# Feeding the first projection with x by channels, and applying the norm's factor at the drains

## The edit

The host hands x over transposed (channels by tokens). It is loaded in eight slices of 128 channels, with the first two weight chunks between them. ScalarE scales each slice by the norm's gain into the high part and squares it; VectorE makes the low part; GpSimd adds up the squares. The products of c_f follow slice by slice on the not yet normalised x. A matmul with ones sums the squares over channels, ScalarE turns them into the factor `rsx`, and each drain multiplies by it, now on VectorE; the tiles with tokens on partitions take it as a column (`rs_xcol`). ScalarE then adds the bias (or applies its function) in a further pass, the stage `z`. ScalarE and VectorE split all weight chunks. c_q is loaded as two chunks and its tiles lie in banks of their own. In wo_b the identity matmuls are gone: x is loaded into `xT` before, and VectorE adds the bank to it.

```diff
-        for s in (("x_norm", 0), ("x_norm", 1), ("x", 0), ("x_norm", 2), ("x_norm", 3), ("x", 1), ("x", 2), ("x", 3)):
...
+        stage("x", 0)
+        stage("w_first", 0)
+        begin("c_f", 0, 1)
+        for k in range(1, 5):
+            stage("x", k)
+            begin("c_f", 0, k + 1)
+        stage("w_first", 1)
+        for k in range(5, KD):
+            stage("x", k)
+            begin("c_f", 0, k + 1)
+            begin("c_f", 1, (1, 3, 5)[k - 5])
+        stage("w_first", 2)
+        stage("x_rs")
+        stage("w_first", 3)
+        begin("c_f", 1, KD)
+        begin("c_q", 0, KD)
         in_tile("c_f", 0, "c_f0")
+        stage("w_first", 4)
         in_tile("c_f", 1, "c_f1")
-        in_tile("c_q", 0, "c_q")
-        in_tile("c_q", 1, "c_q")
+        for p in range(2):
+            stage("z", "c_f", p)
+        stage("params")
+        begin("c_q", 1, KD)
+        in_tile("c_q", 0, "c_q0")
+        stage("x_col")
+        in_tile("c_q", 1, "c_q1")
+        for p in range(2):
+            stage("z", "c_q", p)
         stage("hg_begin")
...
+            sp.dma_start(xin[:, 0, :], x_k[:, 0, :]).then_inc(x_in[0], 16)
+            sp.dma_start(par[:, 0:KD], par_d[:, 0:KD]).then_inc(gmix_in, 16)
+            weights_in(0)
+            for k in range(1, KD):
+                sp.dma_start(xin[:, k, :], x_k[:, k, :]).then_inc(x_in[k], 16)
+                if k == 3:
+                    weights_in(1)
...
+                if name == "wo_b1":
+
+                    sp.wait_ge(tile_done, upto(("yb", 1)))
+                    sp.wait_ge(yb_n, 1)
+                    for i in range(2):
+                        sp.dma_start(xT[:, 4 * i:4 * i + 4, :], x_k[:, 4 * i:4 * i + 4, :]).then_inc(x_back_in[i], 16)
...
-            for c, (name, parts, n) in enumerate(chunks[:FIRST]):
-                pool.wait_ge(raw_in[c % 2], landed[c])
-                pool.tensor_scalar(whi[c % 3][:, 0:n], raw[c % 2][:, 0:n], 1.0, 0.0, ALU.mult, ALU.add).then_inc(first_hi, 1)
...
+            for k in range(1, KD):
+                pool.wait_ge(x_sq, k + 1)
+                if k >= 2:
+                    pool.wait_ge(x_sum, k - 1)
+                pool.tensor_tensor(xsq[:, 0, :], xsq[:, 0, :], xsq[:, k, :], ALU.add).then_inc(x_sum, 1)
...
-            keep_warm(15, x_bank(NB - 1, 1))
+            keep_warm(14, bank[5])
...
-                        mm = pe.transpose(out[:, j * P:j * P + P], htok[:, b, (4 * half + j) * P:(4 * half + j + 1) * P], ident)
-                    mm.then_inc(x_mm, 1)
-                    if half == 1 and b < NB - 1:
-                        keep_warm((6, 4, 2)[b], x_bank(NB - 1, 1))
-                    elif half == 1:
-                        pe.wait_ge(h_lo, 1)
-                        keep_warm(10, x_bank(0, 0))
...
+                    pe.matmul(bank[4][:], cc("ones"), xsq[:, 0, :], start=True, stop=True).then_inc(x_ss, 1)
...
-                elif kind == "wo_b":
-
-                    j = s[1]
-                    if j == 0:
-                        pe.wait_ge(xres_in, 16)
-                    for b in range(NB):
-                        mm = pe.matmul(at_ring(s)[:, b * P:b * P + P], xres[:, b, j * P:j * P + P], ident, start=False, stop=(b == NB - 1))
-                    mm.then_inc(tile_done, 1)
...
+                    A(hH[:, k, :], xin[:, k, :], ACT.Identity, scale=pc("g_mix", k)).then_inc(x_hi, 1)
+                    A(xsq[:, k, :], xin[:, k, :], ACT.Square).then_inc(x_sq, 1)
...
+                    STT(hL[:, k, :], xin[:, k, :], pc("g_mix", k), hH[:, k, :].bitcast(F32), ALU.mult, ALU.subtract).then_inc(x_lo, 1)
...
+                elif kind in ("b_qk", "c_g", "b_o", "a_q", "a_k"):
+
+                    i = s[1]
+                    dve.wait_ge(tile_done, upto(s))
+                    to = {"b_qk": bqk[:, i % 4, 3:T + 3], "c_g": cg[:, i % 2, :], "b_o": bo[:, i % 2, :], "a_q": qT[:, i, :], "a_k": kT[:, i, :]}[kind]
+                    TT(to, at_ring(s)[:], rsx[:], ALU.mult).then_inc(bank_free(s), 1)
...
+                elif kind == "wo_b":
+                    j = s[1]
+                    if j % 4 == 0:
+                        dve.wait_ge(x_back_in[j // 4], 16)
+                    dve.wait_ge(tile_done, upto(s))
+                    TT(xT[:, j, :], xT[:, j, :], at_ring(s)[:], ALU.add).then_inc(bank_free(s), 1)
```

More of the change, by code:

```diff
@@ L53 @@
 PCOL = {}
-for _name, _n in [("g_ffn", 8), ("g_in2", 8), ("g_out", 8), ("b_aq", 4), ("b_ak", 4), ("b_bqk", 4),
+for _name, _n in [("g_mix", 8), ("g_ffn", 8), ("g_in2", 8), ("g_out", 8), ("b_aq", 4), ("b_ak", 4), ("b_bqk", 4),
                   ("b_bo", 2), ("b_cq", 2), ("b_cf", 2), ("b_cg", 2), ("g_cq2", 3), ("g_ckv", 2), ("lb", 2),
@@ L371, in stage @@
             order.append(s)
-        POOL_GAIN = (1, 2)
-        for s in (("x_norm", 0), ("x_norm", 1), ("x", 0), ("x_norm", 2), ("x_norm", 3), ("x", 1), ("x", 2), ("x", 3)):
[L376 to L381, removed]
         def in_chunk(name, at):
@@ L387, in two_blocks @@
             chunk(f"c_f{i}", k_in[:, :, OFF_CF + P * i:OFF_CF + P * i + P])
-        in_chunk("c_q", OFF_CQ)
+        for i in range(2):
+            chunk(f"c_q{i}", k_in[:, :, OFF_CQ + P * i:OFF_CQ + P * i + P])
         chunk("gates", w_gate_d)
@@ L727, in two_blocks @@
         planned, order = order, []
-        due = {last_use[c - FIRST]: c for c in range(FIRST, len(chunks))}
+        by_hand = {s[1] for s in planned if s[0] == "w_first"}
+        due = {last_use[c - FIRST]: c for c in range(FIRST, len(chunks)) if c not in by_hand}
         late = []
@@ L736, in two_blocks @@
                 order.append(late.pop(0))
+                continue
+            if s[0] == "w_first":
+                order += [("w_hi", s[1]), ("w_lo", s[1])]
                 continue
@@ L755, in wait_split @@
         def wait_split(engine, c):
[L757 to L760, removed]
+            engine.wait_ge(w_lo_done, c + 1)
+        z_at = {}
+        for s in order:
+            if s[0] == "z":
+                z_at[s[1:]] = len(z_at) + 1
+            elif s[0] in ("gates", "b_qk", "c_g", "b_o", "a_q", "a_k"):
+                z_at[s] = len(z_at) + 1
         def upto(name):
@@ L772, in drains @@
             return tile_at[name] // 2 + 1
+        EARLY = {("c_q", i): bank[2 + i] for i in range(2)}
         def at_ring(name):
-            return ring[tile_at[name] % 2]
+            return EARLY.get(name, ring[tile_at[name] % 2])
         def v3(ap, b):
@@ L816, in _, with weights_in @@
         def _(sp):
-            x_b = x_d.rearrange("(b p) d -> p b d", p=P)
-            for b in range(NB):
[L819 to L831, removed]
+            x_k = xt_d.rearrange("(k p) t -> p k t", p=P)
+            def weights_in(c):
+                name, parts, n = chunks[c]
                 for at, nk, w, sources in parts:
@@ L837, in _ @@
                         col += src.shape[2]
-                if c == 1:
-                    sp.dma_start(par[:], par_d).then_inc(par_in, 16)
-                    sp.dma_start(con[:, P + 1:], con_d[:, P + 1:]).then_inc(con_rest_in, 16)
+            sp.dma_start(xin[:, 0, :], x_k[:, 0, :]).then_inc(x_in[0], 16)
[5 more added lines that the diff above has]
+                    weights_in(1)
+            sp.dma_start(con[:, 0:2 * P + 1], con_d[:, 0:2 * P + 1]).then_inc(con_in, 16)
+            sp.dma_start(par[:, KD:], par_d[:, KD:]).then_inc(par_in, 16)
+            for c, (name, parts, n) in enumerate(chunks):
+                if c >= 2:
+                    wait_split(sp, c - 2)
+                    weights_in(c)
+                if c == 2:
+                    sp.dma_start(con[:, 2 * P + 1:], con_d[:, 2 * P + 1:]).then_inc(rest_in, 16)
                     for i, (at, w) in enumerate(((OFF_AV, 512), (OFF_BV, 256), (OFF_CI, 256))):
                         to = (0, 512, 768)[i]
-                        sp.dma_start(bias_t[:, to:to + w], b_in_d[at:at + w].partition_broadcast(P)).then_inc(bias_in, 16)
-                    sp.dma_start(lamv[:].rearrange("p a b -> p (a b)"), lam_d.partition_broadcast(P)).then_inc(lam_in, 16)
+                        sp.dma_start(bias_t[:, to:to + w], b_in_d[at:at + w].partition_broadcast(P)).then_inc(rest_in, 16)
+                    sp.dma_start(lamv[:].rearrange("p a b -> p (a b)"), lam_d.partition_broadcast(P)).then_inc(rest_in, 16)
+                if name == "wo_b1":
+                    sp.wait_ge(tile_done, upto(("yb", 1)))
+                    sp.wait_ge(yb_n, 1)
+                    for i in range(2):
+                        sp.dma_start(xT[:, 4 * i:4 * i + 4, :], x_k[:, 4 * i:4 * i + 4, :]).then_inc(x_back_in[i], 16)
                 if name == "gate3":
@@ L892, in open_bank @@
                 n = tile_at[name]
-                if n >= 2:
+                if n >= 2 and name not in EARLY:
                     pe.wait_ge(ring_free[n % 2], n // 2)
-                return ring[n % 2]
+                return at_ring(name)
```

(164 more changed lines are left out.)

79 lines of the change are left out of this document (28 added, 51 removed).

## The program it belongs to

```python
def _rms(x, g):
    xf = x.astype(jnp.float32)
    y = xf * lax.rsqrt(jnp.mean(xf * xf, axis=-1, keepdims=True) + EPS)
    return (y * g.astype(jnp.float32)).astype(x.dtype)

def _mixer(h, ...):
    z = h @ w_in + b_in
    (a_q, a_k, a_v, a_f, b_qk, b_v, b_i, b_f, b_o, c_q, c_f, c_i, c_g) = _split_cols(z)
    ...  # fox attention (a), mLSTM (b), HGRN2 (c)
    return y @ w_out

def first_block(x, ...):
    h = _rms(x, norm_mix_g[l])
    x = x + _mixer(h, lb_all[l], w_in[l], b_in[l], ...)
    h = _rms(x, norm_ffn_g[l])
    x = x + _conv_glu(h, w_up[l], ffn_conv_w[l], ffn_conv_b[l], w_down[l])
    return x
```

## The kernel as it stood

| what | value |
|---|---|
| median of 3 runs | 1191.05 us |
| profiled execution, its own time | 1191.25 us |
| span of that profile | 1189.5 us |
| PE (TensorE matmul) busy | 1148.9 us, 97% |
| PEld (weight load, beside PE) busy | 923.9 us, 78% |
| DVE (VectorE) busy | 704.3 us, 59% |
| ACT (ScalarE) busy | 434.2 us, 37% |
| POOL (GpSimd) busy | 19.8 us, 2% |
| bytes moved by DMA | 96.48 MB |

### One profiled run, no edit

How to read it: one execution, slowest core, us unless ns; L and a number is a source line. 1 busy time by engine, 2 the same in 40 slices (tenths; PEclk the granted TensorE clock), 3 DMA queues, 4 the chain that set the end, 5 groups by cost and what they waited for, 6 DMA issues and landing times. The chain is left out here.

```text
span 1189.5 us, 14812 instructions
## 1 busy us (share of the span) xinstructions
PE 1148.9 (97%) x6045; PEld 923.9 (78%) x6045; DVE 704.3 (59%) x1007; ACT 434.2 (37%) x692; POOL 19.8 (2%) x12
## 2 busy tenths in 40 slices
PE   7999999998999999999999999999989999999997
PEld 4876776787788888888788888788866775888897
DVE  6487665565556888784478755554448536444421
ACT  4513334343334322321232234553346533322323
POOL 6000000000000000000000000000000000000000
PEclk8999999998999999999999999999999999999999
DMA  7431113112102323322332134332211331023301
GB/s 221 142 105 62 48 38 135 42 36 71 36 1 71 116 74 104 98 79 81 114 125 87 51 89 133 102 106 80 68 36 36 106 103 39 30 78 107 124 1 71
DMA packets 102482, 96.48 MB, mean 81 GB/s; under 512 B 5520, under 2 KB 97808, under 8 KB 102416
## 3 DMA queue, kind: packets, MB, share of 16 engines
q1 hardware_dynamic: 102416, 95.55, 25.2%
HBM read 93.44 MB, written 2.10 MB: 80 GB/s over the span
## 5 line engine op out<-in xcount | busy, mean ns | idle before, releaser
L886 PE MATMUL ring<-act_hi,w_hi 128*128 128x512 f32 x856 | 342.9, 401 | 3.3 <-DVE dq L2147 1.9
L888 PE MATMUL ring<-act_hi,w_lo 128*128 128x512 f32 x856 | 334.6, 391 | 0.0
L887 PE MATMUL ring<-act_lo,w_hi 128*128 128x512 f32 x856 | 334.5, 391 | 0.0
L1374 ACT ACTIVATE w_hi<-w_raw 128x2048 fp32r<-128x2048 f32 (+3 forms) x87 | 155.7, 1789 | 261.2 <-PE ring L888 239.4
L886 PEld LDWEIGHTS ring<-act_hi,w_hi 128*128 128x128 f32 x856 | 161.5, 189 | 49.5 <-issue 13.1
L1707 DVE TENSOR_TENSOR w_lo<-w_raw,w_hi 128x2048 fp32r<-128x2048 f32 (+3 forms) x87 | 185.2, 2129 | 10.3 <-ACT w_hi L1374 9.9
L887 PEld LDWEIGHTS ring<-act_lo,w_hi 128*128 128x128 f32 x856 | 161.5, 189 | 33.9 <-issue 2.2
L888 PEld LDWEIGHTS ring<-act_hi,w_lo 128*128 128x128 f32 x856 | 161.2, 188 | 34.1
L886 PE MATMUL ring<-hidH,w_hi 128*128 128x512 f32 x176 | 68.6, 390 | 0.9 <-DVE w_lo L1707 0.9
L887 PE MATMUL ring<-hidL,w_hi 128*128 128x512 f32 x176 | 68.6, 390 | 0.0
L888 PE MATMUL ring<-hidH,w_lo 128*128 128x512 f32 x176 | 68.6, 390 | 0.0
(11 more groups left out here) (331 smaller groups left out, 1679.5 us busy)
## 6 DMA issues: line engine op xcount, KB each, us to landing
w_raw<-in_w_in SPq DMA_DIRECT2D x33, 1024.0 KB, 5.1
w_raw<-in_w_up SPq DMA_DIRECT2D x22, 1024.0 KB, 5.0
w_raw<-in_w_out SPq DMA_DIRECT2D x8, 1024.0 KB, 5.0
w_raw<-in_w_down SPq DMA_DIRECT2D x8, 768.0 KB, 4.9
w_raw<-in_w_down SPq DMA_DIRECT2D x8, 640.0 KB, 4.5
xtok<-in_x SPq DMA_DIRECT2D x4, 512.0 KB, 7.8
xres<-in_x SPq DMA_DIRECT2D x1, 2048.0 KB, 8.9
w_raw<-in_w_pd SPq DMA_DIRECT2D x4, 512.0 KB, 3.4
```

The lines of the kernel that those rows point to most:

```text
L886: pe.matmul(out, ah, bh, start=(first and n == 0), stop=False)
L887: pe.matmul(out, ah, bl, start=False, stop=False)
L888: mm = pe.matmul(out, al, bh, start=False, stop=(last and n == len(pairs) - 1))
L1374: return act.activation(out, src, func, **more)
```

## Expected

The prediction took TensorE to bound the kernel nearly everywhere except the start, where it waits for x. Sum: 1191 - 14 (start) - 6 (residual) + 4 (drains on VectorE) = 1175 us, range 1167 to 1184 us.

## Measured

About level: a run takes 0.36% less time than it did.

The changed kernel takes 1188.36 us (median of 7 runs, 1186.49 to 1189.2) against 1192.93 us (7 runs, 1190.8 to 1194.01): ratio 0.9964, 95% interval 0.9952 to 0.9975. It is faster by 4.6 us where 16 were forecast, and lies above the range.

A forecast was written before the change was run, and what follows sets the result against it.

The forecast's parts named there:

- 14 us gained by the earlier start: Start of the kernel: products begin slice by slice, so the four c_f and c_q tiles end 14 us earlier.
- TensorE bounds the kernel: Nearly everywhere but the start: TensorE is busy 207.53 of 210 us from 47 to 257 us, 103.78 of 108 after.
- the first product moves to about 8 us: Start of the kernel: the first real product, at 25.05 us before, starts at about 8 us.
- the c_f and c_q tiles end near 33 instead of 47 us: Start: 96 products, paced by landing, ScalarE's two passes per slice and VectorE, end near 33 us, 14 us gained.
- VectorE beside GpSimd as a pace: Start: VectorE runs beside GpSimd's sums and helps pace the products; a 128x1024 scaling beside GpSimd took 2.75 us.
- the residual's removal gains 6 of 8 us: Residual's return through TensorE: 8 matmuls, about 1.0 us per tile, go for eight tiles; 6 of 8 us counted.
- 4 us given back by 21 drains on VectorE: Input projection: 21 drains of 0.69 us move from ScalarE to VectorE; late products and norms give back 4 us.

## Looking back

### Why the prediction was wrong

The step that failed is the largest term of the sum, 14 us gained by the earlier start: it brought 5.9 us. The main cause is that VectorE's splits, which now pace the first products, run beside GpSimd's additions of the squares and take about twice their time. Without these seven additions, otherwise unchanged, the kernel took 1181.85 us instead of 1188.36 (on another occasion; the kernel before differed by 0.3 us between the two), and the first product of c_q moved from 29.27 to 23.75 us.

- *Right: TensorE bounds the kernel, and the first product moves to about 8 us.* It stood at 8.67 us, before at 25.05.
- *Wrong: the c_f and c_q tiles end near 33 instead of 47 us.* They end near 41 us; the drain of the last one moved from 47.23 to 41.34 us, and in three more profiles with this start the lead there is 6.2 to 6.4 us. The prediction had named VectorE beside GpSimd as a pace, with a row of 2.75 us for a scaling in that company, but did not work it out slice by slice. A slice's low part took 0.75 us before GpSimd began and came every 1.70 us beside it, a weight chunk's 2.30 instead of 1.23, so that the last slice was split at 21.6 us; without the additions it was at 16.9 us. The Trainium skill, "SBUF — State Buffer", section "Who interferes with whom", says that a VectorE instruction with two inputs in SBUF contends with a GpSimd instruction that reads SBUF; the trace agrees, at a factor of about 2. The trace of the kernel before had held a row of such a price: one operation of VectorE on two tiles took 1.28 us alone and 2.05 beside GpSimd.

```profile
8.06 1.28 DVE L1726 SCALAR_TENSOR_TENSOR htok<-xtok,small,gmix 128x1024 f32<-128x1024 f32 x1 [6.94 <-DMA gmix<-in_g_mix]
...
18.61 2.05 DVE L1726 SCALAR_TENSOR_TENSOR htok<-xtok,small,gmix 128x1024 f32<-128x1024 f32 x1
```

- *Missed: TensorE's clock after the waits.* Having waited 0.75 to 0.78 us for each of slices 2 to 4 and 2.98 us for slice 5, TensorE ran 12 matmuls in 5.0 us at a granted clock of 0.50 (1.2 of 2.4 GHz). With extra matmuls in these waits the clock stayed at 1.00 and c_q started 1.7 us earlier, the additions still there. Of the 8.1 us missing at the start, 5.5 go to the additions (3.8 by slower splits, 1.7 by the clock; 0.3 to 0.4 us less by the other profiles). The last 2.6 us are argued, not shown: with the additions gone VectorE waits for ScalarE, whose two passes take 1.1 to 1.3 us per slice.
- *Wrong in size: the residual's removal gains 6 of 8 us.* It gained 2.3 us between two places that both kernels pass; with the identity matmuls alone put back, that stage took 115.5 us instead of 113.1. They had been work for TensorE in waits of the attention: without them its idle time in the stage grew from 3.87 to 7.96 us, 1.38 us of it in one wait for VectorE, which adds the residual first. The prediction had named such waits and sized them at 2 of 8 us; TensorE's busy time in the stage fell by 6.35 us, and 4.1 came back as waits.
- *Too high, and in part another cause: 4 us given back by 21 drains on VectorE.* Outside one fall of the clock, the lead shrank from 5.89 to 5.60 us and from 3.85 to 3.54 us between 41 and 269 us: 0.6 us in all. Another 1.75 us went with a stretch of 3.4 us at clock 0.50 at 132.7 us. Such a stretch stands near there in all six profiles of the changed kernel and its variants and not in that of the kernel before, so it may belong to the change; what brings it was not tested.
- *Not in the prediction at all: 3.5 us lost where nothing was changed.* In the profile the lead fell from 5.81 us at the first drain of the up projection to 2.3 at the end, by two stretches of 3.4 us at half clock after waits of 1.92 and 2.02 us, which the kernel before passes at full clock. With TensorE delayed by 2.1 us earlier on, both waits passed at full clock in the profile, but five of ten runs took 1190.92 to 1194.47 us all the same. Of the six profiles of the changed kernel and its variants, half clock follows the first wait in five and the second in three. Whether the change makes these falls likelier stays open. A second profile of the unaltered changed kernel had more of them earlier, and a lead of 3.71 us in place of 5.81. Compared at equal mean clock the changed kernel is faster by 6.2 to 7.9 us; the medians show 4.6 and, on another occasion, 5.6 us.

The forecast sum was 14 + 6 - 4 = 16 us. The profile's is 5.9 at the start, minus 0.6 and 1.75, plus 2.3 in the attention, minus 3.5 by the clock: 2.3 us, in two single executions; the medians differ by 4.6 us.

### What to carry to other kernels

When transfers come early enough to start sooner, cost the new chain one slice at a time, each engine in the company it will have; GpSimd work that nobody waits for can still set the pace by slowing VectorE (0.75 to 1.70 us per slice here). Matmuls that fill a wait are worth the part of them that the wait does not take back. Differences of a few us in a TensorE-bound kernel are read at places that both kernels pass, and the mean granted clock of each run is compared beside its time.

### What the runs showed of the hardware that was not expected

- One and the same wait of 1.92 us was followed by full clock in one kernel's execution (17 matmuls in 3.4 us) and by half clock in another's (10 matmuls), with the same instructions around it. Each such stretch cost 1.6 to 1.9 us.
- The unchanged kernel before took from 1189.07 us at a mean clock of 0.990 to 1198.09 us at 0.982: a spread of 9 us, twice the effect of the change.
- VectorE's operations with two SBUF inputs took 1.9 to 2.3 times as long while GpSimd added tiles (0.75 to 1.70 us, 1.23 to 2.30 us).
